# Narrowing the ones beside the mLSTM values from 64 columns to one

## The edit

The value tile has one column of ones for each tile of keys instead of 64, and the product that reads it writes 65 columns of the bank instead of 128. The memset of the ones writes 16 values per partition instead of 1024. The tile takes 65 * 16 values per partition instead of 128 * 16, and the rows of one tile of keys lie 260 bytes apart instead of 512. The two small tiles behind it, `share` and `size`, move down accordingly. Nothing else is changed: VectorE reads column 64 of the bank and ScalarE columns 0 to 63, as before.

```diff
@@ -3464,7 +3464,7 @@
-        vs = K.sb(scope, f"{tag}_v", [P, 2, NT, 2 * DV])
+        vs = K.sb(scope, f"{tag}_v", [P, 2, NT, DV + 1])
@@ -3517,7 +3517,7 @@
                     for j in range(t + 1):
-                        last = mm(K.ps[:, 6 + t % 2, 0:2 * DV], weights[half][:, j, (t - 4 * half) * P:(t - 4 * half + 1) * P],
+                        last = mm(K.ps[:, 6 + t % 2, 0:DV + 1], weights[half][:, j, (t - 4 * half) * P:(t - 4 * half + 1) * P],
                                   vs[:, x, j, :], start=(j == 0), stop=(j == t))
@@ -3571,7 +3571,7 @@
-            nc.vector.memset(vs[:, :, :, DV:2 * DV], 1.0)
+            nc.vector.memset(vs[:, :, :, DV:DV + 1], 1.0)
```

## What the kernel has to compute

```python
def _mlstm(z, conv_w, conv_b, b_i, b_f, norm_g):
    ...
    def step(carry, inp):
        c_st, n_st, m_st = carry
        qc, kc, vc, lic, lfc = inp
        b = jnp.cumsum(lfc, axis=-1)
        dmat = jnp.where(causal, b[..., :, None] - b[..., None, :] + lic[..., None, :], -jnp.inf)
        m_inter = b + m_st[..., None]
        m_t = jnp.maximum(m_inter, jnp.max(dmat, axis=-1))
        inter = jnp.exp(m_inter - m_t)
        s = jnp.einsum('bhtk,bhsk->bhts', qc, kc) * jnp.exp(dmat - m_t[..., None])
        num = jnp.einsum('bhts,bhsv->bhtv', s, vc) + inter[..., None] * jnp.einsum('bhvk,bhtk->bhtv', c_st, qc)
        den = jnp.sum(s, axis=-1) + inter * jnp.einsum('bhk,bhtk->bht', n_st, qc)
        h = num / jnp.maximum(jnp.abs(den), jnp.exp(-m_t))[..., None]
        ...
```

## Baseline

| | |
|---|---|
| median of 3 runs | 3062.76 us (3057.79 to 3063.43) |
| the profiled execution | 3062.76 us, span 3061.0 us |
| TensorE matmuls | 2714.0 us busy, 89% of the span |
| TensorE weight loads | 2259.8 us, 74% |
| VectorE | 2074.5 us, 68% |
| ScalarE | 1387.4 us, 45% |
| GpSimd | 597.2 us, 20% |
| mean granted TensorE clock | 0.942 |

### One profiled run, no edit

One profiled execution on the slowest core, in us unless ns is written; L12 is line 12 of the kernel. 1 busy time (PEld: TensorE's weight loads), 2 busy tenths in 40 slices (PEclk: granted clock), 3 DMA queues, 4 the chain that ended last, 5 costly groups with the idle time before them and its releaser, 6 DMA issues. The chain is left out here.

```text
span 3061.0 us, 41793 instructions
## 1 busy us (share of the span) xinstructions
PE 2714.0 (89%) x14250; PEld 2259.8 (74%) x14250; DVE 2074.5 (68%) x2603; ACT 1387.4 (45%) x2211; POOL 597.2 (20%) x386
## 2 busy tenths in 40 slices
PE   5999996789969999999499997777788799999998
PEld 4888785777858888888477786656667588887886
DVE  3996516865469999998635355666454888887677
ACT  4122326632238888887432213466344433333444
POOL 1223221710001121110222120100200534332000
PEclk9999998899969999999799998888999899999999
DMA  3112227734169999999512221030214122332734
GB/s 101 37 49 76 80 72 265 268 131 141 64 228 413 416 415 416 413 415 372 186 49 72 70 73 42 12 115 1 56 62 152 28 83 83 83 83 66 248 103 159
DMA packets 269182, 474.18 MB, mean 155 GB/s; under 512 B 35229, under 2 KB 154052, under 8 KB 269028
## 3 DMA queue, kind: packets, MB, share of 16 engines
q1 hardware_dynamic: 239700, 402.33, 37.2%
q10 hardware_dynamic: 20480, 39.85, 3.5%
q0 software_dynamic: 8848, 29.96, 2.9%
HBM read 379.72 MB, written 92.35 MB: 154 GB/s over the span
## 5 line engine op out<-in xcount | busy, mean ns | idle before, releaser
L2142 DVE TENSOR_TENSOR e_w_lo<-e_ring,e_w_hi 128x1024 fp32r<-128x1024 f32 x384 | 446.6, 1217 | 47.4 <-ACT e_w_hi L2069 47.4
L2069 ACT CAST e_w_hi<-e_ring 128x1024 fp32r<-128x1024 f32 x384 | 377.1, 1048 | 35.4 <-PE banks L2002 28.5
L2000 PE MATMUL banks<-e_w_hi,e_xT_hi 128*128 128x512 f32 x512 | 203.3, 397 | 0.0
L2002 PE MATMUL banks<-e_w_hi,e_xT_lo 128*128 128x512 f32 x512 | 200.4, 391 | 0.0
L2001 PE MATMUL banks<-e_w_lo,e_xT_hi 128*128 128x512 f32 x512 | 200.1, 391 | 0.0
L956 DVE SCALAR_TENSOR_TENSOR conv<-x_first,vectors,conv 128x1024 f32<-128x1024 f32 x120 | 186.6, 1555 | 9.7 <-issue 0.9
L940 POOL TENSOR_TENSOR p_w_lo<-p_w,p_w_hi 128x1024 fp32r<-128x1024 f32 (+1 forms) x48 | 111.6, 2327 | 338.3 <-ACT p_w_hi L866 338.3
L2878 PE MATMUL banks<-u_sums,u_w_hi 128*128 128x512 f32 (+1 forms) x364 | 140.1, 385 | 11.1 <-DVE u_sums L3057 9.6
L1943 POOL COPY e_pick<-expert_index 128x1 int32 x31 | 64.5, 2081 | 417.6 <-PE banks L1993 407.2
L804 PE MATMUL banks<-h_hi,p_w_hi 128*128 128x512 f32 x352 | 141.3, 401 | 1.3 <-POOL p_w_lo L940 1.3
L2879 PE MATMUL banks<-u_sums,u_w_hi 128*128 128x512 f32 (+1 forms) x364 | 139.9, 384 | 0.0
(11 more groups left out here) (659 smaller groups left out, 7447.3 us busy)
## 6 DMA issues: line engine op xcount, KB each, us to landing
e_ring<-in_w_gate_e_dram SPq DMA_DIRECT2D x128, 512.0 KB, 6.3
e_ring<-in_w_up_e_dram SPq DMA_DIRECT2D x128, 512.0 KB, 6.8
e_ring<-in_w_down_e_dram SPq DMA_DIRECT2D x128, 512.0 KB, 5.4
u_w<-in_ffn_w_up_dram SPq DMA_DIRECT2D x44, 512.0 KB, 5.8
expert_results<-nothing SPq DMA_DIRECT2D x1, 16384.0 KB
expert_results<-e_y ACTq DMA_DIRECT2D x32, 512.0 KB, 7.6
p_w<-in_w_in_dram SPq DMA_DIRECT2D x24, 512.0 KB, 3.8
t_raw<-in_ffn_w_down_dram SPq DMA_DIRECT2D x11, 1024.0 KB, 7.6
```

What stands on the lines that cost most here:

```text
L2000: mm(bank, xT_hi[:, b, k, :], w_hi[:, part, cols], start=(k == 0), stop=False)
L2002: last = mm(bank, xT_lo[:, b, k, :], w_hi[:, part, cols], start=False, stop=(k == KT - 1))
L2069: nc.scalar.copy(w_hi[:, part, :], experts.ring[:, slot, :]).then_inc(w_rounded, 1)
L2142: tt(w_lo[:, part, :], experts.ring[:, slot, :], w_hi[:, part, :].bitcast(F32), ALU.subtract).then_inc(w_split, 1)
```

## A guess before measuring

ScalarE's exponentials and VectorE's products were taken to set the stage's pace, weight loads the product's. Passes 0, last passes 0.5 and opening 0.5 made 1.0 us: 3062.76 - 1.0 = 3061.8 us, range 3057 to 3065.5.

## On the chip

The kernel now needs 0.7% more time.

The changed kernel took 3082.79 us (median of 6 runs, 3074.43 to 3090.56), the kernel before, beside it, 3060.28 us (6 runs, 3056.58 to 3063.89): the ratio is 1.007, with a 95% interval of 1.0055 to 1.0086. It is slower by 0.7%, 22.5 us between the medians, where 3061.8 us was forecast.

What follows compares the result with a forecast made beforehand.

Steps and rivals of the forecast that it cites:

- Step 1: mLSTM stage: ScalarE's exponentials and VectorE's products mostly set the pace; VectorE waited for the narrow product seven times, 5.2 us.
- Step 2: Changed product's 288 passes: the weight load, 0.11 us a pass, sets the pace, not the columns; saving 0.
- Step 3: Last pass of each run: ends 0.05 us sooner; 0.35 us at seven waits, 1.6 on all tiles, 0.5 counted.
- Step 4: Stage opening: the 0.91 us memset shrinks to almost nothing, returning 0 to 0.9 us of TensorE's wait; 0.5 counted.
- the strongest way to a slower time: mLSTM stage: fewer columns let the clock fall to 1.2 GHz in part, adding 4 to 8 us, 3069 us; slower 0.06.
- a rival of odd widths: From the 96-column run's forecast: 65 columns are bad for being odd, so 96 gives 3060 us, clock near 1.00; no chance given.

## Review

### Why the prediction was wrong

**The main cause.** The change was forecast to save 1.0 us; it cost 22.5 us instead. TensorE's granted clock fell from 1.00 (2.4 GHz) to 0.50 (1.2 GHz) in most of the mLSTM stage (its mean over a middle head went from 1.00 to 0.64), because the passes of the changed product stream 65 columns instead of 128. The stage, from its first score product to its last weighted product, grew from 75.1 to 98.3 us. With 128 columns of which 63 hold zeros that nobody reads, the kernel took 3059.07 us beside 3059.66 for the kernel before (ratio 0.9993, interval 0.9979 to 1.0006), at a clock of 1.00. With 65 columns but the old tile and the old memset it took 3078.58 us (ratio 1.0065). So it is the width of the product, and neither the data in its columns nor the layout of the tile.

**That the clock is what costs** is shown within one execution of the kernel with 65 columns and the old tile. One head ran its narrow passes at 1.00 and the next the same instructions at 0.50:

```profile
2199.72 1.87 PEld L3520 LDWEIGHTS banks<-ml_v,ml_weights 128*128 128x128 f32 x16
...
2220.99 3.53 PEld L3520 LDWEIGHTS banks<-ml_v,ml_weights 128*128 128x128 f32 x16
```

16 loads took 1.87 us, as with 128 columns before the change, and then 3.53. The first head as a whole, up to GpSimd's copy of values behind it, took 23.0 us with the clock kept, 22.7 us before the change, and 28.3 us in the changed kernel. In the changed kernel a head in the middle of the stage, from one copy of values by GpSimd to the next, took 24.4 us instead of 18.2; 6.2 us for each of four heads is 25 us, near the 23.2 us by which the stage grew.

**Step 1, who sets the pace.** The prediction said that ScalarE and VectorE mostly set it, since VectorE waited for the product in only seven places, 5.2 us. The trace of the kernel before bears this out at its clock, but it did not hold at half the clock: the wait grew to 14.8 us, and ScalarE's wait for the mask product ahead of its exponentials from 2.2 to 12.9 us.

**Step 2, no saving in the passes.** The prediction took the weight load, 0.11 us a pass, as the pace for 128 and 64 columns alike. At a clock of 1.00 this is right, 1.87 us for 16 loads at either width. At 0.50 a pass took 0.21 us, and the prediction's sum has no such term. If the loads set the pace, fewer columns mean that the array streams for less of the time. That the clock falls for this reason is argued only; that it falls at 65 columns and not at 128 is shown.

**Step 3, the last pass of a run.** It was to end 0.05 us sooner. The shortest record fell from 270 to 218 ns, as forecast. The 0.5 us counted for it can't be seen beside the clock's fall.

**Step 4, the opening.** The prediction counted 0.5 us for the shorter memset. The memset went from 0.91 to 0.07 us, but the first score product started at 2179.49 us in both traces. The DMA issues of GpSimd that TensorE waits for still had one long issue, 0.95 us in place of 1.41. The stage was entered 0.3 us later, so that TensorE's wait ahead of this product went from 7.25 to 6.94 us; but it was 6.91 us also in a kernel with the old memset (the one with 65 columns for query tiles 4 to 7 alone). So the term measured 0 to 0.3 us, and no run ties even that to the memset.

**The step that failed** is the clock, which the sum took as unchanged. The prediction named its fall as the strongest way to a slower time, but counted nothing for it in the sum, and gave it a chance of 0.06 and a size of 4 to 8 us, by letting a tenth of the passes and their neighbours run at half speed. The median pass was hit, not a tenth: the median weight load of the line went from 192 to 333 ns, and the stage grew by 23.2 us. A row of the kernel before pointed there. The window-attention stage multiplies the same kind of data by 64 columns, and its clock (the third number from the end) was 0.86 against 1.00 in most of the mLSTM stage:

```profile
1990.00:2080.00 90.00, 59.45 (x316) 48.68 (x315) 58.36 (x162) 62.76 (x183) 1.68 (x4) 0.86 0.29 97
```

That stage also has long idle times of TensorE (49 us before this product), so the row alone did not prove it, but it deserved more than 0.06.

**What the fall does not need.** It needs no long idle time. In the kernel with 65 columns and the old tile the clock fell at 2212 to 2213 us amid working passes, and TensorE's longest wait in the 4 us to 2213 was 0.54 us. The kernel before has a wait of 0.54 us at the same place of a head and keeps its clock. By the Trainium skill, "TensorE: Matmul & The Clock Gate", section "What's actually happening", the gate sets the clock by how busy the array has been; the trace agrees with the two levels, 0.50 and 1.00, and with a fall at 65 columns that 128 columns don't show. The section "HAM oscillation — how this bites in real kernels" of the same page of the Trainium skill explains falls by idle gaps; no such gap is in this trace, where PE's records filled 6.00 of 6 us at 0.50. The busy share of matmul records is then no sign that the clock is safe. By "Perfetto Trace Analysis" of the Trainium skill, section "Identifying the Most-Contended Engine", that share is a poor measure of how near TensorE is to its peak, since pipelined instructions look smaller in a trace. The trace agrees that it misleads, though here by the clock: 29 matmuls in the 6 us at 6.00 busy of the changed kernel, 47 in the 6 us at 5.16 of the kernel before.

**What stays open.** How the loss is spread over the runs of passes isn't settled. Narrow passes for query tiles 0 to 3 alone cost 0.07% (interval -0.07 to 0.2), for tiles 4 to 7 alone 0.33% (0.19 to 0.46), and both together 0.7%. In the profiled executions the stage grew by 6.0, 12.8 and 23.2 us. With tiles 0 to 3 narrow the clock fell in every head in or just behind the last narrow run, ten wide passes that followed took 2.31 us instead of 1.35, and it came back during the wide runs. So wide products bring the clock back; that this makes each half cost less than its share is argued only. Three filler products of 384 columns ahead of each run of tiles 4 to 7 did not help: 3087.85 us against 3082.79 for the changed kernel, with the clock kept in some heads and lost in others. For the product as a whole three widths were measured: 65 columns lost the clock in every head of the changed kernel, 96 in the last head only (3062.29 us, ratio 1.0012), 128 in none. An even width next to 65 was not measured, so that against a rival of odd widths there is only the clock's fall at 96 columns.

### What to carry to other kernels

Where the weight load sets the pace of narrow products, as here, cutting columns from them may save no time and can cost some: look at the granted clock of the stretch before and after, by stage, and not at PE's busy share. Columns that look wasted may hold the clock up for all that runs beside them; here 63 columns of ones, or of zeros, were free and worth some 22 us. If such a product has to be narrowed, the short runs with wide products between them are the better place (1.5 us between the medians here, within noise, although the clock fell there too). Measure one kernel that keeps the width with zeros.

### What the runs showed of the hardware

- Products of plain 32-bit data with 65 and with 128 columns had the same pace, 0.11 us a pass, at a granted clock of 1.00; at 0.50 the 65-column passes took (3.53 - 0.33) / 15 = 0.21 us.
- The clock fell with no idle time over 0.54 us in the 4 us up to the fall, and columns of zeros held it as well as columns of ones (3059.07 us against 3059.66).
- Rows of 260 bytes and an odd number of columns did no harm to the pace that shows: 6 loads took 0.74 us against 0.75 in the kernel before, where both had the full clock.
- Products of 128 columns pay for a lowered clock as the narrow ones do: ten passes took 2.31 us just behind the fall and 1.35 us at 1.00.
- Whether a head keeps its clock differs from head to head in one execution: with 65 columns and the old tile the first head had its passes of tile 7 at 1.00 and the other three at 0.50.
